# Attention of a hybrid encoder layer: outputs moved next to the scores, turned results moved between the transpositions of P

## The edit

TensorE's order in a set was scores, turn P (two steps), outputs of the set before, turn P (two steps), turned results of the set before. It becomes scores, outputs of the set before, turn P (two steps), turned results of the set before that one, turn P (two steps). VectorE and ScalarE follow in their orders, and the stores are issued one set later. The amount of work is the same.

```diff
@@ sync
-                if step.g >= 11 and step.g % 4 == 3:
-                    store((step.g - 11) // 4)
-            for four in range(len(steps) // 4 - 2, len(steps) // 4):
+                if step.g >= 15 and step.g % 4 == 3:
+                    store((step.g - 15) // 4)
+            for four in range(len(steps) // 4 - 3, len(steps) // 4):
                 store(four)
@@ tensor
                 for step in steps[first + 4:first + 8]:
                     scores(step)
+                if four:
+                    outputs_of(four - 1)
                 turn_p(steps[first])
                 turn_p(steps[first + 1])
-                if four:
-                    outputs_of(four - 1)
+                if four >= 2:
+                    turn_o(four - 2)
                 turn_p(steps[first + 2])
                 turn_p(steps[first + 3])
-                if four:
-                    turn_o(four - 1)
             outputs_of(fours - 1)
+            turn_o(fours - 2)
             turn_o(fours - 1)
@@ scalar
                 if more:
                     exponentials(steps[first + 4])
+                    exponentials(steps[first + 5])
                 copy_p(steps[first + 1])
                 if more:
-                    exponentials(steps[first + 5])
                     exponentials(steps[first + 6])
                 copy_p(steps[first + 3])
@@ vector
                     maximum(steps[first + 5])
+                if four:
+                    copy_ot(four - 1)
                 copy_p(steps[first])
                 if not four:
                     finish_late()
                 if more:
                     maximum(steps[first + 6])
-                if four:
-                    copy_ot(four - 1)
-                if more:
                     maximum(steps[first + 7])
+                if four >= 2:
+                    copy_o(four - 2)
                 copy_p(steps[first + 2])
-                if four:
-                    copy_o(four - 1)
             copy_ot(fours - 1)
+            copy_o(fours - 2)
             copy_o(fours - 1)
```

## What the kernel has to compute

```python
scores = jnp.einsum('nbqhd,nbkhd->nbhqk', qb, kw) * (HEAD_DIM ** -0.5)
scores = jnp.where(valid[None, :, None], scores, -jnp.inf)
lse = jax.nn.logsumexp(scores, axis=-1)
p = jnp.exp(scores - lse[..., None])
o = jnp.einsum('nbhqk,nbkhd->nbqhd', p, vw)
```

## The kernel as it stood

| | |
|---|---|
| time, median of three | 3639.6 us (3636.52 to 3642.2) |
| profiled execution | 3648.34 us, span 3646.4 us |
| TensorE matmul busy | 3538.9 us (97%) |
| TensorE weight load busy | 2814.8 us (77%) |
| VectorE / ScalarE / GpSimd busy | 2057.5 / 1441.4 / 1490.2 us |
| from 2250 to 3045 us (attention), busy | matmul 780.34, weight load 647.57, VectorE 675.86, ScalarE 663.40 us of 795 |
| granted TensorE clock in that stretch | 1.00 |

### Its profile

The page is one execution under the profiler, slowest core; times in us unless marked ns, Lnnn a source line. Parts: engine busy times, 40 slices in busy tenths (PEclk is TensorE's granted clock), DMA queues, the critical chain, the costliest instruction groups (busy, mean ns, idle before and its releaser), DMA issues. The chain is left out here.

```text
span 3646.4 us, 57063 instructions
## 1 busy us (share of the span) xinstructions
PE 3538.9 (97%) x20917; PEld 2814.8 (77%) x20917; DVE 2057.5 (56%) x4182; ACT 1441.4 (40%) x3713; POOL 1490.2 (41%) x1366
## 2 busy tenths in 40 slices
PE   6999999999999999899999999999999998999998
PEld 5887887887777677677777777888888887888887
DVE  2283056207727643455345535888888887655554
ACT  3122122312211133232433245888888884222222
POOL 4454444344435564666566653432433333000000
PEclk9999999999999999999999999999999999999999
DMA  4534343322337545334553445565554545444442
GB/s 167 176 98 139 121 147 95 126 94 76 114 125 256 196 148 194 125 127 136 164 191 115 145 131 149 131 153 135 135 138 120 142 128 188 164 150 159 163 153 98
DMA packets 366862, 520.81 MB, mean 143 GB/s; under 512 B 23244, under 2 KB 253204, under 8 KB 364564
## 3 DMA queue, kind: packets, MB, share of 16 engines
q1 hardware_dynamic: 330131, 402.15, 35.1%
q0 software_dynamic: 27072, 94.39, 8.6%
q10 hardware_dynamic: 9408, 20.97, 1.6%
HBM read 333.52 MB, written 183.89 MB: 142 GB/s over the span
## 5 line engine op out<-in xcount | busy, mean ns | idle before, releaser
L1939 ACT ACTIVATE attn_p_sb<-attn_p_sb,attn_o_sb 128x256 f32<-128x256 f32 (+1 forms) x1152 | 532.9, 466 | 96.9 <-DVE attn_o_sb L1985 96.9
L1985 DVE CUSTOM_DVE_ANT_0 attn_p_sb<-attn_s_ps,shared_rows 128x256 f32<-128x256 f32 (+1 forms) x1152 | 376.9, 375 | 21.9 <-PE attn_s_ps L1869 15.6
L1198 PE MATMUL late_out<-h_hi,shared_rounded 128*128 128x512 f32 x1152 | 304.8, 417 | 1.7 <-PEq L209 1.7
L531 DVE SCALAR_TENSOR_TENSOR shared_space<-front_chan,front_consts,shared_space 128x1024 f32<-128x1024 f32 (+2 forms) x144 | 295.3, 2050 | 5.1
L1882 PE MATMUL attn_pt_ps<-ident,attn_p_sb 128*128 128x128 f32 x1920 | 273.5, 281 | 6.4 <-DVE attn_pt_sb L1997 5.4
L1198 PEld LDWEIGHTS late_out<-h_hi,shared_rounded 128*128 128x128 f32 x1152 | 218.5, 191 | 76.2 <-issue 28.5
L525 DVE TENSOR_SCALAR shared_space<-front_chan,front_consts 128x1024 f32<-128x1024 f32 (+2 forms) x36 | 53.9, 1496 | 373.5 <-ACT front_chan L399 373.5
L1882 PEld LDWEIGHTS attn_pt_ps<-ident,attn_p_sb 128*128 128x128 f32 x1920 | 205.2, 141 | 68.9 <-ACT attn_p_sb L1939 31.7
L1475 DVE COPY_PREDICATED late_m<-masks,late_seg 128x512 f32<-128x512 uint32 x96 | 70.5, 734 | 325.8 <-ACT late_m L1350 325.8
L1897 PE MATMUL attn_ot_ps<-attn_pt_sb,attn_v 128*64 128x128 f32 x3840 | 241.4, 276 | 0.0
L1897 PEld LDWEIGHTS attn_ot_ps<-attn_pt_sb,attn_v 128*64 128x64 f32 x3840 | 206.6, 137 | 24.1 <-issue 24.1
(11 more groups left out here) (252 smaller groups left out, 7978.1 us busy)
## 6 DMA issues: line engine op xcount, KB each, us to landing
front_w_raw<-w_in POOLq DMA_DIRECT2D x84, 512.0 KB, 4.1
shared_first_lanes<-s_o SPq DMA_DIRECT2D x24, 1584.0 KB, 6.5
s_o<-attn_o_sb SPq DMA_DIRECT2D x128, 264.0 KB, 3.3
late_xb<-s_xb SPq DMA_DIRECT2D x48, 640.0 KB, 5.9
shared_space<-w_in POOLq DMA_DIRECT2D x70, 256.0 KB, 3.8
shared_first_lanes<-w_in POOLq DMA_DIRECT2D x70, 256.0 KB, 4.4
s_zs<-shared_space SPq DMA_DIRECT2D x48, 256.0 KB, 2.0
s_v<-shared_space SPq DMA_DIRECT2D x48, 256.0 KB, 2.1
```

What stands on the lines that cost most here:

```text
L531: nc.vector.scalar_tensor_tensor(a, chan[n % 2][:, k:k + conv.tokens], consts[:, at:at + 1], a, ALU.mult, ALU.add).then_inc(sem["tap_done" ...
L1198: last = nc.tensor.matmul(out[u][:, :], w[s][:, k, :], h[:, k, half], start=first, stop=h is h_lo and k == KT - 1)
L1939: last = nc.scalar.activation(cut, cut, ACT.Exp, scale=-1.0, bias=o_sb[g // 4 % ring][:, g % 4, h, VW:OW], accum_out=o_sb[g // 4 % ring][: ...
L1985: last = nc.vector.tensor_tensor_reduce(out=p_sb[g % 6][:, h, 0:width], in0=s_ps[g % 4][h][:, 0:width], in1=mask[:, step.pattern.strip(ste ...
```

## Timing with the edit

Slower: a run takes 0.75% more time than it did.

The changed kernel takes 3664.39 us (median; 3662.97 to 3671.9), against 3640.9 us (3636.52 to 3643.24) for the kernel before in the same runs: a ratio of 1.0075, 95% interval 1.0061 to 1.0089. It is slower by 23.5 us. The profiled execution took 3671.9 us, its span is 3670.1 us.

The account below looks back on a forecast made before the run. TensorE was taken to set the pace in steps with two key blocks. At best 0.34 us a set, less a 0.18 wait, left 0.16; over 94 pairs of copies about 15 us, so 3627 us, range 3609 to 3643.

Parts of the forecast that it names:

- the stores' lost slack: Attention output ring: results are copied out a set later, so the five output buffers have some 6 us less slack against stores.
- strongest way to a slower time: Attention minima wait for stores: 0.1 us a set over 144 sets would make 3654 us; slower by over 0.2%, chance 0.17.
- Two crossings: TensorE, sets with two key blocks: the change leaves two crossings between products and transpositions, saving at best 0.34 us a set.
- the price of going between products and transpositions: TensorE in attention: gaps of 0.17 to 0.33 us at four of five changes of kind were read as this price.
- the opposite as a caveat: TensorE, scores to outputs: if this change, with different tile shapes, costs a gap too, the gain is close to nothing.
- The wait that comes back: Second pair of turnings waits for VectorE's copies: 1.64 us latency against 1.46 of TensorE work, some 0.18 us a set.
- Sets with one key block: Attention sets held by VectorE, whose work is unchanged; they were to give nothing.

## Afterwards

### Why the prediction was wrong

Forecast were 3627 us and a faster kernel; measured were 3664.39 us, slower by 23.5. (The forecast's own sum, 15 us off 3639.6, gives 3625; no term says where the other 2 us come from.)

**The main cause is the shortened slack of the output ring.** The change begins each store a set later, while the minima of a set five further on still need that buffer. In the changed kernel they wait 16 times for stores, 33.6 us in all (three of these waits, 8.5 us, the profile puts down to a turning, but they end with a store's landing), against once, 6.2 us. Such a wait moves into exponentials, turnings and, after the idle time, a lower granted clock (0.83 over ten microseconds). The changed kernel with one more output buffer takes 3628.15 us, 36 us less, without a single such wait, and its long visits together are 35.5 us shorter; the kernel before with one buffer fewer, no order changed, takes 3676.23 us, 37 us more than with five.

**The step that failed: the stores' lost slack stood at nothing in the sum.** The prediction named this mechanism as its strongest way to a slower time, at 0.1 us a set and with a chance of 0.17, but its forecast treated the set of lost slack, some 6 us, as spare. The two runs with one buffer more or fewer put it at 36 and 37 us. Two rows of the profile before, with the landing time of the store in them, could have sized it:

```profile
2364.92 8.67 SPq L1814 DMA_DIRECT2D s_o<-attn_o_sb  x3
...
2373.57 0.42 DVE L1985 CUSTOM_DVE_ANT_0 attn_p_sb<-attn_s_ps,shared_rows 128x256 f32<-128x256 f32 x1 [0.38 <-PE attn_s_ps L1869]
```

The first is a store behind four loads of values (and two later stores); it landed 6.6 us after its issue. The second is the minimum that needs its buffer, 8.65 us after the issue. So 2 us were to spare, and a set of one key block, 4.15 us, was taken away: by that estimate the minimum comes 2.1 us too early, once in each long visit, and the wait in that place, in the second long visit of the changed kernel, is 2.50 us. The one wait of 6.2 us before says less: it is in the first visit, where the store was issued at 2258.98 us, 9.2 us after its results were in the buffer, behind loads of queries and keys.

Nor is the loss spread over all sets: the short visits stay at 33.5 us, and the long visits lose up to 6.7 us each. There the loads of values, or of queries and keys, come just before the stores that are waited for, and the sets of one key block, at 4 us, leave the store the least time.

**Two crossings were to go; one went.** The prediction took the gaps of 0.17 to 0.33 us for the price of going between products and transpositions, and so expected scores to outputs to be free, with the opposite as a caveat. They show 0.33 us, as scores to turning had. So one gap of about 0.17 us went in place of two.

**The wait that comes back was mis-sized, and its reason was wrong.** It was put at 0.18 us a set, from the results copy standing ahead of the copy of turned P; the sum took 0.65 us for each copy where its row has 0.69, and with the row's figure it gives 0.26. The second pair of turnings starts 0.70 us after the turned results begin, whose loads took 0.43 us in the kernel before: a wait of 0.27 us. That 0.26 is so near is luck, for the results copy is not the cause: with one more output buffer and VectorE's two copies exchanged (turned P first, the results after it), the second pair starts 1.50 us after the first in place of 1.53, and the period stays at 6.37 us. It is 0.69 us from the start of a turning until the copy of its bank can begin, and the copy takes another 0.68; a pair of turnings and the turned results do not cover that. From start to start, in the changed kernel against the one before, the first pair takes 0.20 us less (0.83), the turned results 0.11 more (0.70), the second pair 0.15 more (1.02) and the scores 0.01 more: a set with two key blocks takes 6.37 in place of 6.30 us, not the 6.14 that the sum gave.

**Sets with one key block were said to give nothing.** They fall from 4.15 to 3.96 us, and of the mixed sets around them some fall (4.99 to 4.80, 5.42 to 4.81) and some rise (5.04 to 5.53). Over an undisturbed long visit all this nearly cancels: 66.9 us against 67.1. By these visits the order on its own is worth about nothing; what it asks of the buffers made the time.

### What to carry to other kernels

When a step is moved a set later, count what its buffers are held for, in sets and then in microseconds of the shortest sets, and set that against the time the stores take to land under load, not against their median. Take the rows where other loads go out just before a store. A wait for a store in the profile before points to a thin ring only if that store was issued on time. And to overlap a copy that frees a bank, count from the start of the work that fills it until the copy is through.

### What the runs showed of the hardware that was not expected

A store's median landing time is alike before and after (3.3 and 3.2 us over the whole attention), yet it was the rare landings that counted: one buffer more or less on either side moved the kernel by 36 or 37 us with the same bytes moved. The shortest landing of a store in the changed kernel's trace is 1.9 us; one issued right behind four loads of values took 6.6, and the longest that a minimum waited for 9.6.

TensorE's gap goes by what ran before it more than by what follows: after the scores of two key blocks it is 0.33 us, whether turnings or outputs come next, and 0.17 us after outputs or at the return to scores. After the scores of one key block, whose matmuls have 128 columns for each load of weights and not 256, it is 0.12 us, in the kernel before and in the changed one. So the 0.33 us is not the price of a crossing alone; that the columns make the difference was not tried by itself.
